# A decoder step on one core: column-tiled sample attention, softplus with one table set, and the tail's additions on TensorE

## The chip, the cores and the metric

The kernel runs on one core of one Trainium2 chip; the other seven are idle. The metric is the device time of one execution in microseconds, the median of several. Everything is float32.

## The reference: what is computed

One layer of a decoder, for two groups of requests that share weights: a prompt of 1024 positions and 8 sequences of 8 new positions each with 2048 cached ones. Cut to what matters here:

```python
def sb_attend(q, k, v, q_pos, k_pos, bias):                   # stick-breaking attention, 8 heads of 128
    z = q.k * SB_SCALE + bias                                  # per head
    causal = k_pos[None, :] < q_pos[:, None]
    log_fail = jnp.where(causal, jax.nn.log_sigmoid(-z), 0.0)  # = -softplus(z)
    log_a = z + lax.cumsum(log_fail, axis=3, reverse=True)
    a = jnp.exp(jnp.where(causal, log_a, -jnp.inf))
    return jnp.einsum('bhqk,bkhd->bqhd', a, v)

def peer(x, wq, subkeys, u_tab, v_tab):                        # 16384 one-neuron experts, blocks of 128 rows
    ...                                                        # idx: 8 heads x top 16 = 128 experts per token
    g = jax.nn.softmax(top, axis=-1)
    hid = jnp.einsum('thkd,td->thk', u_tab[idx], xb)
    act = g * jax.nn.gelu(hid)
    return jnp.einsum('thk,thkd->td', act, v_tab[idx])
```

The layer is: input projection; three branches (spatial gating, stick-breaking attention, softmax attention into 256 memory tokens); their gated sum; a projection and LN1; then PEER and LN2. For the sample group the stick-breaking attention runs over pages of a cache, found through a page table.

## The kernel before, in words

The 1024 prompt rows are tiles 0 to 7 of 128 rows; the 64 sample rows are tile 8, held twice (in partitions 0 to 63 and 64 to 127) so that its 128 experts are handled as two halves of 64. Tiles are processed in three groups (`GROUPS`): tiles 0 and 1, tiles 2 to 4, tiles 5 to 8. Each group runs through the stages `project`, `local_branches`, `attend_prompt`, (in the third group) `attend_sample`, `gated_sum`, `mix_and_norm`, `route`, with a meeting of all engines but GpSimd between stages. `route` writes the scores from which PEER picks its experts.

PEER (class `Peer`) runs beside this on VectorE, ScalarE, GpSimd and the DMA engines, one group behind. For each tile there are 32 units of 4 rows; a "row" here is one expert of each of the 128 tokens: a gather of 128 x 2048 floats (1 MB; the expert's u and v side by side) into one of 8 buffers `row` (issued by GpSimd, L1566, with the indices copied four at a time into `staged`, L1577). VectorE takes the dot product of the u half with x1 (`dot`, L1754), ScalarE takes the gelu of four of them (L1654), VectorE weighs them (`weigh`, L1760) and adds each v half, times its coefficient, into y (`add`, L1770). The additions of unit j - 1 stand between the dots of unit j. `added` is the semaphore that frees a buffer: a gather waits until the row 8 before it has been added. The top-k of the next tile (class `TopK`, L1356 to L1434) is strewn between these steps (`EARLY_PARTS`; for tiles 1 and 4, whose successors' scores come late, all in the last quarter: `LATE_PARTS`). After a tile's last addition VectorE does LN2 (`norm`), and ScalarE stores it and sets y to alpha times the next x1.

In the front, `Background` hands out PEER's steps: `shares` says how many steps each stage takes, and the stage calls `bg.vector` and `bg.scalar` at fixed places in its own loops. The limit for the third group is tile 4's unit 24. What is left then, eight units of tile 4, tiles 5 to 7 and the half tile 8, is done by `Peer.rest`, 480 rows in all, with TensorE idle. I call this the tail, and its part from tile 5 on is where the change acts. The last tile's gather starts only after VectorE has moved the indices of its second half (`halved`), which it does after tile 7.

`attend_prompt` takes (head, query tile, 512 keys) pieces, 16, 32 and 48 in the three groups, four in flight. Softplus is max(x, ln(1 + exp(min(x, 40)))) with x = z + bias: VectorE `cap` (L628), ScalarE exp (L662) and ln (L664), VectorE max (L638), a scan for the running sum (L643), a subtraction (L648), ScalarE exp (L669), transposes on TensorE (L594), a copy (L676), the products with V (L603). Exp and ln come from different table sets as the kernel is compiled, so each piece has two ACT_TABLE_LOADs, listed under the lines of the instructions that need them.

`attend_sample` goes through the 8 sequences; per sequence the memory branch, then a block of the 8 new keys ("n"), then four chunks of four pages (512 keys). For z, the weights are the 8 queries of one head set into 64 columns (`qpad`, otherwise zero), so that eight products, one for each head, add up in 64 partitions (head, query) (L1213). The attention weights are transposed (L1195, `aT`), and for each page all 64 (head, query) columns are multiplied by all of V, 1024 wide (L1202); from that 64 x 1024 result, eight products with `sel` pick each head's own block (L1220). K and V chunks are double-buffered; the SyncE queue loads a K chunk when z two chunks before is done and a V chunk when the sum two chunks before is done, in that order. The `unwaited` increments (`apart`) only keep two waits from being put into one instruction.

## Time and profile before

| | us |
|---|---|
| median of 3 runs | 5219.49 (5214.43 to 5241.15) |
| the profiled execution | 5217.44 |
| its span | 5215.6 |
| VectorE busy | 3676.9 |
| TensorE busy (matmul) | 2732.2 |
| GpSimd busy | 1502.4 |
| ScalarE busy | 1161.1 |

PE is TensorE's matmuls, PEld its weight loads, DVE VectorE, ACT ScalarE, POOL GpSimd, SP SyncE. In the forty slices a digit is the busy share in tenths, PEclk the granted clock of TensorE in tenths of full speed. A row of busy times by stage is: stretch from:to, its length, then for PE, PEld, DVE, ACT and POOL the busy us and the number of instructions begun (x), then the granted clock, the mean busy share of the 16 DMA engines and GB/s. A row of a group by line is: line, engine, operation, output<-inputs, shapes, count | busy us, mean ns of one | us that the engine was idle just before them, and what ended most of it. A row in order of time is: start us, length us, engine, line, operation, and in brackets the idle time before it. A float32 product on TensorE shows as two MATMUL records. Times of stages: the first `attend_prompt` lies at 235 to 308 us, the second at 990 to 1190, the third at 2085 to 2405, `attend_sample` at 2412 to 3123, the end of the front at 3700.

### The profile page before, as it was taken

The numbers are of one execution on the slowest core, as the hardware profiler recorded it, in microseconds if no ns is written. First come the engines' busy times: TensorE is split into PE (matmuls) and PEld (weight loads), VectorE is DVE, ScalarE is ACT, GpSimd is POOL, SyncE is SP. The second block draws the span as 40 slices with busy tenths as digits, with TensorE's granted clock in tenths as the row PEclk, the third lists the DMA queues.
The fourth block names the chain that finished last, engine by engine and source line by source line (L and its number), as shares of the span: only waits on it lengthen the run. The fifth ranks groups of instructions, "written<-read, shape, count | busy, mean of one in ns | idle before, by whom it ended". The sixth has DMA issues, their size and how long they took to land. (4 is left out here: it accounts for less than half of the span.)

```text
span 5215.6 us, 35243 instructions
## 1 busy us (share of the span) xinstructions
PE 2732.2 (52%) x8368; PEld 1495.1 (29%) x8368; DVE 3676.9 (70%) x6451; ACT 1161.1 (22%) x1815; POOL 1502.4 (29%) x1385
## 2 busy tenths in 40 slices
PE   8678884457866983456898978977300000000000
PEld 6466642344533332343232323433200000000000
DVE  0111367895766888896454546877799989989988
ACT  0330101582211102695343431211000000000000
POOL 0000033232322343111111112323244444445544
PEclk9789996568978995677898988988655555555555
DMA  5234499778888998657889878989689899899898
GB/s 203 94 133 161 153 379 338 249 254 330 347 345 330 364 389 307 218 195 285 334 320 352 312 279 327 372 337 382 249 305 363 330 355 353 339 358 364 337 353 321
DMA packets 311553, 1579.54 MB, mean 303 GB/s; under 512 B 36407, under 2 KB 95851, under 8 KB 155630
## 3 DMA queue, kind: packets, MB, share of 16 engines
q0 software_dynamic: 158288, 1151.42, 58.3%
q1 hardware_dynamic: 122558, 377.48, 19.2%
q10 hardware_dynamic: 30560, 49.03, 2.5%
q8 instruction: 50, 0.82, 0.1%
q14 instruction: 97, 0.79, 0.0%
HBM read 1526.55 MB, written 50.99 MB: 302 GB/s over the span
## 5 line engine op out<-in xcount | busy, mean ns | idle before, releaser
L1566 POOL DMA_INDIRECT peer_row<-in_peer_uv,peer_staged x1088 | 1344.5, 1236 | 2966.8 <-DVE peer_y L1770 2777.1
L1754 DVE SCALAR_TENSOR_TENSOR peer_row<-peer_row,peer_x 128x1024 f32<-128x1024 f32 x1088 | 1326.5, 1219 | 279.7 <-DMA peer_row<-in_peer_uv,peer_staged 225.4
L1770 DVE SCALAR_TENSOR_TENSOR peer_y<-peer_row,peer_coef,peer_y 128x1024 f32<-128x1024 f32 x1088 | 1391.4, 1279 | 0.2
L1654 ACT ACTIVATE peer_coef<-peer_hid 128x4 f32<-128x4 f32 x272 | 55.8, 205 | 2303.5 <-DVE peer_row L1754 2302.1
L243 PE MATMUL pr_b<-pr_xT,pr_w 128*128 128x256 f32 (+2 forms) x1152 | 390.7, 503 | 106.5 <-DMA pr_xT<-in_xT 76.7
L814 PE MATMUL gs_gp<-gs_xT,gs_w 128*128 128x256 f32 (+2 forms) x1152 | 392.9, 495 | 52.1 <-DMA gs_w<-in_w_gate 47.9
L243 PEld LDWEIGHTS pr_b<-pr_xT,pr_w 128*128 128x128 f32 x1152 | 226.0, 197 | 269.8 <-issue 178.8
L814 PEld LDWEIGHTS gs_gp<-gs_xT,gs_w 128*128 128x128 f32 x1152 | 223.1, 194 | 210.4 <-issue 144.2
L1213 PE MATMUL sa_z<-sa_kc,sa_qpad 128*64 128x512 f32 x512 | 258.4, 664 | 32.5 <-DMA sa_kc<-in_cache_k 32.5
L824 PE MATMUL gs_bp<-gs_brT,gs_w 128*128 128x256 f32 (+2 forms) x768 | 265.7, 495 | 18.2 <-DMA gs_brT<-scratch_mT 13.3
L1003 PE MATMUL rt_b<-mg_zT,rt_w 128*128 128x256 f32 (+2 forms) x768 | 256.2, 498 | 31.9 <-DMA rt_w<-in_w_q 31.9
L1202 PE MATMUL sa_o<-sa_vc,sa_aT 128*64 128x512 f32 x512 | 230.0, 603 | 15.1 <-ACT sa_aT L1311 15.1
L594 PE MATMUL at_aTp<-at_ident,at_soft 128*128 128x128 f32 x288 | 73.5, 382 | 229.6 <-ACT at_soft L669 229.6
L243 PE MATMUL pr_b<-pr_w,pr_xT 128*128 128x512 f32 x432 | 188.7, 598 | 8.9 <-ACT pr_st L284 8.9
L1003 PEld LDWEIGHTS rt_b<-mg_zT,rt_w 128*128 128x128 f32 x768 | 149.6, 195 | 137.9 <-issue 65.1
L1559 POOL DMA_DIRECT2D peer_score<-scratch_scores x9 | 5.0, 555 | 632.5 <-SPq L1948 627.3
L824 PEld LDWEIGHTS gs_bp<-gs_brT,gs_w 128*128 128x128 f32 x768 | 147.3, 193 | 125.7 <-issue 79.1
L922 PE MATMUL mx_mp<-mx_w,mg_zT 128*128 128x512 f32 x288 | 135.0, 630 | 56.0 <-DMA mx_w<-in_w_out 51.6
L434 DVE BATCH_NORM_STATS2 lb_stats<-lb_gv 128x6 f32<-128x512 f32 x9 | 6.2, 689 | 198.7 <-DMA lb_uT<-scratch_uT 198.7
L1577 POOL COPY peer_staged<-peer_index 128x4 uint32 x272 | 145.2, 534 | 2.9 <-POOL peer_index L1590 1.0
L1213 PEld LDWEIGHTS sa_z<-sa_kc,sa_qpad 128*64 128x64 f32 x512 | 75.5, 152 | 206.6 <-issue 205.8
L1654 ACT ACT_TABLE_LOAD x102 | 130.9, 1283 | 15.6 <-DVE peer_out L730 6.9
(199 smaller groups left out, 3682.8 us busy)
## 6 DMA issues: line engine op xcount, KB each, us to landing
sa_kc<-in_cache_k SPq DMA_DIRECT2D x128, 512.0 KB, 8.4
sa_vc<-in_cache_v SPq DMA_DIRECT2D x128, 512.0 KB, 7.4
pr_w<-in_w_in SPq DMA_DIRECT2D x27, 2048.0 KB, 11.0
gs_w<-in_w_gate SPq DMA_DIRECT2D x36, 1024.0 KB, 9.6
rt_w<-in_w_q SPq DMA_DIRECT2D x24, 1024.0 KB, 8.5
peer_row<-in_peer_uv,peer_staged POOLq DMA_INDIRECT x1088, 7.7
gs_w<-in_w_br SPq DMA_DIRECT2D x24, 512.0 KB, 5.3
gs_w<-in_w_br SPq DMA_DIRECT2D x12, 1024.0 KB, 7.8
```

What stands on the lines that cost most here:

```text
L243: last = pe.matmul(out, lhsT(k), rhs(k), start=k == 0, stop=k == KD - 1)
L814: last = pe.matmul(gate_ps[j % 2][:, 0:n], wbuf[ug % 3][:, k, mf * P:(mf + 1) * P], xT[:, k, c0:c0 + n], start=k == 0, stop=k == KD - 1)
L824: last = pe.matmul(branch_ps[j % 2][:, 0:n], wbuf[ub % 3][:, k, mf * P:(mf + 1) * P], brT[:, KOFF[b] + k, c0:c0 + n], start=k == 0, stop=k ...
L922: last = pe.matmul(mix_ps[j % 4][:], zT[:, k, n * P:(n + 1) * P], w[:, c, k, :], start=k == 0, stop=k == KD - 1)
L1003: last = pe.matmul(bank[j % 4][:, 0:n], wbuf[u % 3][:, k, b * P:(b + 1) * P], xT[:, k, c0:c0 + n], start=k == 0, stop=k == KD - 1)
L1202: last = pe.matmul(o_ps[:, hf * 512:(hf + 1) * 512], aT[s][:, k * R:(k + 1) * R], vc[s][:, k, hf * 512:(hf + 1) * 512], start=False, stop= ...
L1213: last = pe.matmul(z[s][:], qpad[:, h * R:(h + 1) * R], kc[s][:, :, h * P:(h + 1) * P], start=h == 0, stop=h == HEADS - 1)
L1566: pool.indirect_dma_start(out=self.row[b][:], out_offset=None, in_=dr["peer_uv"], in_offset=bass.IndirectOffsetOnAxis(ap=self.staged[slot] ...
L1577: pool.tensor_copy(self.staged[s][:], self.index[:, bass.ds((i * self.BLOCK + s) * ROWS, ROWS)])\
L1654: act.activation(self.coef[:, c], self.hid[:, c], ACT.Gelu_apprx_tanh).then_inc(self.gelued, 1)
L1754: v.scalar_tensor_tensor(out=self.row[b][:, 0:D], in0=self.row[b][:, 0:D], scalar=1.0, in1=self.x1[:], op0=ALU.mult, op1=ALU.mult, accum_o ...
L1770: v.scalar_tensor_tensor(out=self.y[:], in0=self.row[b][:, D:2 * D], scalar=self.coef[:, col:col + 1], in1=self.y[:], op0=ALU.mult, op1=AL ...
```

## The change

Three edits in one.

*Softplus.* It becomes max(x, 0) + ln(1 + exp(-|x|)), with -|x| made as z - 2 max(x, 0) and the bias added by the exp. VectorE does `rectify` and `fold` in place of the minimum and the maximum; the scan adds both its operands. ScalarE loads the table set that holds exp and ln once at a stage's start, and again after each place at which a background step worked.

*Sample attention.* 128 partitions in place of 64: four strips of 32 partitions, each with two heads (16 queries and 16 unused). The product of a head goes to its strip's columns only, and V is multiplied only by the two heads that own those 256 columns.

*Tail.* From tile 5 on, ScalarE makes a diagonal matrix from each coefficient column, and TensorE multiplies it with the v half of the row, adding up in PSUM over a whole tile; `norm` adds the two halves to y. The ring of rows grows from 8 to 16 buffers, x1 has a second one, GpSimd stages 32 indices at a time, and the loops over tiles on VectorE and ScalarE are written out.

```diff
@@ attend_prompt @@
-                v.tensor_scalar(soft[k % RING][:, 0:n], z[k % RING][:, 0:n], bias[:, h:h + 1], CAP,
-                                ALU.add, ALU.min).then_inc(capped, 1)
+                v.tensor_scalar(positive[k % RING][:, 0:n], z[k % RING][:, 0:n], bias[:, h:h + 1], 0.0,
+                                ALU.add, ALU.max).then_inc(rectified, 1)
+            def fold(k):
...
+                v.scalar_tensor_tensor(out=soft[k % RING][:, 0:n], in0=positive[k % RING][:, 0:n], scalar=-2.0,
+                                       in1=z[k % RING][:, 0:n], op0=ALU.mult, op1=ALU.add).then_inc(folded, 1)
...
+                if k + 2 < N:
+                    rectify(k + 2)
                 v.wait_ge(logged, 2 * k + 2)
-                v.scalar_tensor_tensor(out=sf, in0=zz, scalar=b, in1=sf, op0=ALU.add,
-                                       op1=ALU.max).then_inc(softened, 1)
-                if k + 2 < N:
-                    cap(k + 2)
...
-                v.tensor_tensor_scan(out=total[:, ::-1], data0=one[:].to_broadcast([P, n]), data1=sf[:, ::-1],
-                                     initial=0.0 if is_first else sums[(k - 1) % 2][:, 0:1], op0=ALU.mult,
+                v.tensor_tensor_scan(out=total[:, ::-1], data0=positive[k % RING][:, 0:n][:, ::-1], data1=sf[:, ::-1],
+                                     initial=0.0 if is_first else sums[(k - 1) % 2][:, 0:1], op0=ALU.add,
                                      op1=ALU.add).then_inc(softened, 1)
...
+                if k + 2 < N:
+                    fold(k + 2)
...
-                act.activation(sf, sf, ACT.Exp).then_inc(logged, 1)
+                act.activation(sf, sf, ACT.Exp, bias=bias[:, h:h + 1]).then_inc(logged, 1)
...
+            def beside(i):
+                if bg.scalar(act, "prompt", i, 2 * N):
+                    act.preload_act_table_set(EXP_AND_LN)
@@ attend_sample (HH = 2 heads in each of HJ = 4 strips of W = 32 partitions) @@
-                    for h in range(HEADS):
-                        last = pe.matmul(z[s][:], qpad[:, h * R:(h + 1) * R], kc[s][:, :, h * P:(h + 1) * P],
-                                         start=h == 0, stop=h == HEADS - 1)
+                    for hh in range(HH):
+                        for j in range(HJ):
+                            h = HH * j + hh
+                            last = pe.matmul(z[s][W * j:W * (j + 1), :], qpad[:, j, hh, :],
+                                             kc[s][:, :, h * P:(h + 1) * P], start=hh == 0, stop=hh == HH - 1)
...
                     for k in range(CHUNK_PAGES):
-                        for hf in range(2):
-                            last = pe.matmul(o_ps[:, hf * 512:(hf + 1) * 512], aT[s][:, k * R:(k + 1) * R],
-                                             vc[s][:, k, hf * 512:(hf + 1) * 512], start=False,
+                        for j in range(HJ):
+                            last = pe.matmul(o_ps[W * j:W * (j + 1), :], aT[s][:, k * P + W * j:k * P + W * (j + 1)],
+                                             vc[s][:, k, HH * P * j:HH * P * (j + 1)], start=False,
                                              stop=c == NCH - 1 and k == CHUNK_PAGES - 1)
...
-                for h in range(HEADS):
-                    last = pe.matmul(fin_ps[:, 0:R], osb[:, h * P:(h + 1) * P], sel[:, h, :], start=h == 0,
-                                     stop=h == HEADS - 1)
+                for hh in range(HH):
+                    last = pe.transpose(fin_ps[:, hh * P:(hh + 1) * P], osb[:, hh * P:(hh + 1) * P], ident[:])
@@ Peer.norm @@
+        if n >= self.tail:
+            v.wait_ge(self.y_set, n + 1 if self.units_of(n) == UNITS else n + 2)
+            for hf, part in enumerate(self.y_ps[(n - self.tail) % 2]):
+                c = slice(hf * 512, (hf + 1) * 512)
+                v.tensor_tensor(self.y[:, c], self.y[:, c], part[:], op=ALU.add).then_inc(self.topped, 1)
+            v.wait_ge(self.topped, 2 * (n - self.tail) + 2)
@@ Peer.rest, tiles 5 to 8 (RING = 16, STAGE = 32) @@
+            def block_of_rows(n, i, half, first_block):
+                pool.tensor_copy(staged[half][:], self.index[:, bass.ds((2 * i + half) * self.STAGE, self.STAGE)])\
+                    .then_inc(staging, 1)
...
+                    if not first_block or at >= self.RING:
+                        pool.wait_ge(self.added, added_through(r - self.RING))
...
+                    pool.indirect_dma_start(
+                        out=row[at % self.RING][:], out_offset=None, in_=dr["peer_uv"],
...
+            for n, units in tiles:
+                pool.wait_ge(self.picked, self.KSTEP * n + self.KSTEP)
+                if n == last:
+                    pool.wait_ge(self.halved, 1)
...
+        @block.tensor
...
+                        pe.wait_ge(diaged, r - nth(first, 0, 0) + 1)
+                        for hf, part in enumerate(self.y_ps[(n - first) % 2]):
+                            done = pe.matmul(part[:], diag[r % (2 * ROWS)][:],
+                                             row[place(j, k)][:, D + hf * 512:D + (hf + 1) * 512],
+                                             start=j == 0 and k == 0, stop=j == units - 1 and k == ROWS - 1)
+                        done.then_inc(self.added, 1)
...
+            def diagonals(n, j):
+                act.wait_ge(self.weighted, UNITS * n + j + 2)
+                for k in range(ROWS):
+                    r = nth(n, j, k)
+                    act.wait_ge(self.added, added_through(r - 2 * ROWS))
+                    act.activation(diag[r % (2 * ROWS)][:], ident[:], ACT.Copy,
+                                   scale=self.coef[:, ROWS * j + k:ROWS * j + k + 1]).then_inc(diaged, 1)
...
+            for n, units in tiles:
+                following = self.parts(n)
+                for j in range(units):
+                    if j or n > first:
+                        diagonals(*((n, j - 1) if j else (n - 1, UNITS - 1)))
+                    act.wait_ge(self.dotted, nth(n, j, 0) + 3 * ROWS)
...
+                    act.activation(self.coef[:, c], self.hid[:, c], ACT.Gelu_apprx_tanh).then_inc(self.gelued, 1)
+                    if j == 1:
+                        self.finish_tile(act, n - 1)
+                        self.store_tile(act, n - 1, n)
...
+            def step(n, j, k):
...
+                dot(n, j, k)
+                if k == 0:
+                    self.weigh(v, *((n, j - 1) if j else (n - 1, UNITS - 1)))
+                if n == first and j == 0:
+                    self.add(v, n - 1, UNITS - 1, k)
+                self.next_rounds(ROWS - k)
...
+                if j == 1:
+                    self.norm(v, n - 1)
```

## Rows read from the trace of the kernel before

**Rows 1.** the page's forty slices: TensorE, its clock, the DMA engines
```profile
PE   8678884457866983456898978977300000000000
...
PEclk9789996568978995677898988988655555555555
DMA  5234499778888998657889878989689899899898
```

**Rows 2.** busy time by stage (windows)
```profile
235.00:308.00 73.00, 37.29 (x152) 32.21 (x152) 27.01 (x64) 63.96 (x112) 0.00 (x0) 0.57 0.17 51
990.00:1190.00 200.00, 102.08 (x402) 78.48 (x401) 189.39 (x285) 163.64 (x234) 61.31 (x52) 0.63 0.71 247
2085.00:2405.00 320.00, 170.41 (x727) 126.37 (x726) 279.35 (x400) 254.81 (x345) 62.35 (x65) 0.72 0.61 209
2412.00:3123.00 711.00, 609.77 (x1640) 210.83 (x1640) 365.40 (x701) 252.44 (x352) 105.78 (x103) 0.89 0.85 324
...
3837.00:5196.00 1359.00, 0.00 (x0) 0.00 (x0) 1251.09 (x2123) 48.02 (x138) 652.62 (x564) 0.50 0.93 352
```

**Rows 3.** groups of instructions by line, tail
```profile
L1566 POOL DMA_INDIRECT peer_row<-in_peer_uv,peer_staged x448 | 580.2, 1295 | 686.1 <-DVE peer_y L1770 588.0 <-POOL peer_staged L1577 81.3 <-issue 16.7
L1770 DVE SCALAR_TENSOR_TENSOR peer_y<-peer_row,peer_coef,peer_y 128x1024 f32<-128x1024 f32 x450 | 576.1, 1280 | 0.0
L1754 DVE SCALAR_TENSOR_TENSOR peer_row<-peer_row,peer_x 128x1024 f32<-128x1024 f32 x450 | 549.7, 1221 | 97.7 <-DMA peer_row<-in_peer_uv,peer_staged 79.0 <-DMA peer_x<-scratch_x 15.2
```

**Rows 4.** two stretches of 20 us inside the tail (windows)
```profile
4200.00:4220.00 20.00, 0.00 (x0) 0.00 (x0) 19.09 (x29) 0.33 (x2) 11.13 (x10) 0.50 1.01 407
...
4640.00:4660.00 20.00, 0.00 (x0) 0.00 (x0) 19.25 (x45) 3.24 (x5) 6.70 (x7) 0.50 0.76 290
```

**Rows 5.** DMA counts and issues, tail
```profile
DMA packets 66234, 478.12 MB, mean 352 GB/s; under 512 B 7361, under 2 KB 7361, under 8 KB 8385
...
peer_row<-in_peer_uv,peer_staged POOLq DMA_INDIRECT x448, 7.5
```

**Rows 6.** groups by line, sample attention
```profile
L1213 PE MATMUL sa_z<-sa_kc,sa_qpad 128*64 128x512 f32 x512 | 258.4, 664 | 32.5 <-DMA sa_kc<-in_cache_k 32.5
...
L1303 ACT ACT_TABLE_LOAD x40 | 51.3, 1283 | 0.7
...
L1263 DVE TENSOR_TENSOR_SCAN sa_loga<-sa_one,sa_first,sa_soft 64x512 f32<-64x512 f32 x32 | 41.2, 1286 | 1.1
...
L1255 DVE TENSOR_SCALAR sa_soft<-sa_z,sa_bias 64x512 f32<-64x512 f32 x32 | 23.7, 742 | 138.2 <-PE sa_z L1213 138.2
```

**Rows 7.** TensorE in order of time, one z chunk and one V chunk
```profile
2639.64 7.03 PE L1213 MATMUL sa_z<-sa_kc,sa_qpad 128*64 128x512 f32 x16
...
2647.54 7.08 PE L1202 MATMUL sa_o<-sa_vc,sa_aT 128*64 128x512 f32 x16 [0.47 <-ACT sa_aT L1311]
```

**Rows 8.** DMA count, sample attention
```profile
DMA packets 52215, 230.23 MB, mean 324 GB/s; under 512 B 6571, under 2 KB 6571, under 8 KB 41707
```

**Rows 9.** groups by line, third prompt attention
```profile
L664 ACT ACT_TABLE_LOAD x48 | 61.6, 1283 | 0.9
...
L638 DVE SCALAR_TENSOR_TENSOR at_soft<-at_z,at_bias,at_soft 128x512 f32<-128x512 f32 (+2 forms) x48 | 32.6, 679 | 12.5 <-ACT at_soft L664 12.5
```

**Rows 10.** groups by line, first prompt attention
```profile
L584 PE MATMUL at_z<-at_kh,at_qh 128*128 128x128 f32 x32 | 11.1, 450 | 25.8 <-DMA at_vh<-out_v 25.8
...
L594 PE MATMUL at_aTp<-at_ident,at_soft 128*128 128x128 f32 x24 | 8.7, 430 | 15.9 <-ACT at_soft L669 15.9
```

**Rows 11.** TensorE in order of time: four records cold, eight warm
```profile
2691.87 3.42 PE L1163 MATMUL sa_m<-sa_mv,sa_probT 128*32 128x512 f32 x4 [0.31 <-ACT sa_probT L1289]
...
3228.42 3.60 PE L824 MATMUL gs_bp<-gs_brT,gs_w 128*128 128x512 f32 x8
```

**Rows 12.** GpSimd in order of time, a gather issued without a wait
```profile
5011.82 0.94 POOL L1566 DMA_INDIRECT peer_row<-in_peer_uv,peer_staged  x1 [0.30 <-issue]
```

**Rows 13.** VectorE in order of time, the last four additions
```profile
5197.40 5.25 DVE L1770 SCALAR_TENSOR_TENSOR peer_y<-peer_row,peer_coef,peer_y 128x1024 f32<-128x1024 f32 x4
```

More of the change, by code:

```diff
@@ L49 @@
 NEG = -1e30
-CAP = 40.0
 GATE_W = 256
@@ L150, in scalar @@
     def scalar(self, act, stage, i, places):
-        self.peer.scalar(act, self.steps(stage, i, places), self.limit)
+        return self.peer.scalar(act, self.steps(stage, i, places), self.limit)
     def vector(self, v, stage, i, places):
@@ L517, in attend_prompt @@
         bias = ph.sb("bias", [P, HEADS])
-        one = ph.sb("one", [P, 1])
+        positive = [ph.sb(f"positive{i}", [P, 512]) for i in range(RING)]
         qh = [ph.sb(f"qh{i}", [P, tiles * P]) for i in range(HR)]
@@ L694, in _ @@
                     soften(k + 1)
-                bg.scalar(act, "prompt", 2 * k, 2 * N)
+                beside(2 * k)
                 weigh(k)
@@ L700, in _ @@
                     keep(k - 2)
-                bg.scalar(act, "prompt", 2 * k + 1, 2 * N)
+                beside(2 * k + 1)
             copy(N - 1)
@@ L1490, in __init__ @@
     def __init__(self, sem, dr, ph, n_tiles, late):
-        self.dr, self.n_tiles, self.late = dr, n_tiles, late
+        self.dr, self.n_tiles, self.late, self.tail = dr, n_tiles, late, max(late) + 1
         self.lng = ph.sb("lng", [P, D])
@@ L1592, in tile @@
             apart(pool, dr["unwaited"])
-            if following and not late:
+            if not late:
                 load_score(pool, n + 1)
@@ L1610, in _ @@
             n = 0
-            for stop in sorted({0, last, *self.late}):
+            for stop in sorted({0, *self.late}):
                 if stop - n > 1:
@@ L1859, in _ @@
+            diagonals(last, tiles[-1][1] - 1)
             self.scalar_close(act)
@@ L1862, in _ @@
         def _(v):
-            n0 = -(-self.v_at // per_tile)
-            self.vector(v, per_tile, n0 * per_tile)
-            with v.Fori(n0, last) as n:
-                for j in range(UNITS):
-                    for k in range(ROWS):
-                        self.vector_step(v, n, j, k, True, EARLY_PARTS)
-            rows, second = self.HALVES[1]
-            v.wait_ge(self.picked, self.KSTEP * self.n_tiles)
-            v.tensor_copy(self.index_next[rows, 0:self.TKN // 2], self.index_next[rows, second]).then_inc(self.halved, 1)
@@ L1872, in _, with dot @@
-            for j in range(self.units_of(last)):
-                for k in range(ROWS):
-                    self.vector_step(v, last, j, k, True, None)
-            self.vector_close(v)
+            def dot(n, j, k):
+                v.wait_ge(row_loaded[place(j, k)],
+                          16 * ((nth(n, j, k) - nth(first, 0, 0)) // self.RING + 1))
+                if j == 0 and k == 0:
+                    v.wait_ge(self.x1_loaded, 16 * n + 16)
+                col = ROWS * j + k
+                u = row[place(j, k)][:, 0:D]
+                v.scalar_tensor_tensor(out=u, in0=u, scalar=1.0, in1=self.x1_of(n)[:], op0=ALU.mult, op1=ALU.mult,
+                                       accum_out=self.hid[:, col:col + 1]).then_inc(self.dotted, 1)
@@ new lines, in _ @@
+            self.vector(v, per_tile, first * per_tile)
+            for n, units in tiles:
+                if n == last:
+                    rows, second = self.HALVES[1]
+                    v.wait_ge(self.picked, self.KSTEP * self.n_tiles)
+                    v.tensor_copy(self.index_next[rows, 0:self.TKN // 2], self.index_next[rows, second])\
+                        .then_inc(self.halved, 1)
+                for j in range(units):
+                    for k in range(ROWS):
+                        step(n, j, k)
@@ L1880 @@
+            self.weigh(v, last, tiles[-1][1] - 1)
+            self.norm(v, last)
 GROUPS = (
@@ L1952, in build @@
                         gate.close(block)
-                peer.rest(block)
+                with (tail_ph := Phase(nc, "tail")).ctx:
+                    peer.rest(block, sem_of(own, "tail", lasting), tail_ph)
 def kernel(**inputs):
```

316 lines of the change are left out of this document (207 added, 109 removed).

## The prediction

> **What bounds the kernel now.** I read the page's forty slices first [rows 1], then the busy time by stage [rows 2], then in each stage the waits, the groups by line and the DMA counts. The profiled execution took 5217.4 us, its span is 5215.6 us, and the median of the three timed runs is 5219.5 us: I sum against the execution's own time, and the 2 us between it and the median need no correction.
>
> The slices show no single bound: TensorE is full in some stages of the front and absent from the last ten slices, where the DMA engines are at 8 and 9 tenths. So each part of the change is priced in its own stage.
>
> *Tail.* From 3837 us, when the first rows of tile 5 are fetched, to 5196 us, the last dot product, lie 1359 us with 448 expert rows: 3.03 us a row. VectorE is busy 92% of that, the DMA engines 93%, at 352 GB/s [rows 2, 3, 5]. The gathers spend 588 us waiting until an addition (L1770) frees one of the eight row buffers, and VectorE waits 79 us for rows to land [rows 3]. So it is a loop of two nearly full resources, closed by a short ring.
>
> *Sample attention.* 711 us for 8 sequences, 89 us each, TensorE busy 86% at a clock of 0.89, DMA at 0.85 [rows 2]. VectorE waits 138 us for the scores z, TensorE 32.5 us for K pages [rows 6]: TensorE is the bound here. Of the 89 us about 30 go to z and 28 to the sums over V, 16 records each per chunk, 7.03 and 7.08 us [rows 7], four chunks a sequence.
>
> *Prompt attention.* Three stages of 73, 200 and 320 us [rows 2]. ScalarE loads two tables for each piece, 1.28 us each [rows 9]. In the second and third, VectorE is busy 95% and 87%: the third holds about 20 us at its start in which TensorE waits for the first keys. In the first, where no PEER work runs beside it, ScalarE is busy 64 of 73 us.
>
> **The change, part by part.**
>
> *1. The tail's additions on TensorE.* Removed from VectorE: 448 additions of 1.28 us, 576 us [rows 3]. What is left on VectorE is 1251 − 576 = 675 us, half of the stage, so it no longer bounds it. Added on ScalarE: 448 diagonals of 128 x 128; it is busy 48 of 1359 us now, and even at 1 us each they fit. Added on VectorE: two additions from PSUM per tile, eight in all, at the 0.68 us of a 512-wide operation that reads PSUM [rows 9]: 5 us, hidden. Added on TensorE: two products of 128 x 512 for a row, four records. Four such records took 3.42 us at 1.2 GHz; eight took 3.60 us at 2.4 GHz, so four 1.80 us [rows 11]. GpSimd issues without a wait every 0.94 + 0.30 us [rows 12], under half of the row time: no bound, and the ring of 16 makes its wait for `added` reach sixteen rows back.
>
> What is late next is the DMA. At the present share of 0.93 the stage holds 1359 x 0.93 = 1264 us of full DMA time; 478.1 MB in that time is 378 GB/s [rows 2, 5], and a single stretch shows 407 at a share of 1.01, while one with the top-k's wide operations falls to 290 GB/s at 0.76 [rows 4]. The deeper ring bridges those dips: a row is held for its unit's remaining dots, the gelu and its product, some 16 us or six rows at 2.8 us each, so about ten stay for transfers, and one takes 7.5 us from issue to landing [rows 5]. One gap stays: the last tile's gather still waits for `halved`, which follows tile 7's last dot (8 us). The two x1 buffers hide loads that cost 15 us now; in a stage bound by the DMA that is not a further gain. I take 1265 us, the gap paid by stretches above 378 GB/s: 94 us less. The ends: 0, if the share cannot rise, and 478.1/0.407 = 1175 us plus the gap, 176 us less. TensorE has 2.8 us for a row: enough at 2.4 GHz, too little at 1.2, but then it never stops, and in the slices where TensorE is busy 8 or 9 tenths the clock is at 8 or 9 tenths too, and at 5 where it idles [rows 1].
>
> At the end, four additions of 1.3 us after the last dot become four diagonals, four rows of product at 1.2 to 2.4 GHz (7 to 14 us) and two PSUM additions; 5 us become about 8 to 14 [rows 11, 13]. I take 3 us more, with 9 as the end. The stretch from 3700 to 3837 us, the rest of tile 4 with the whole top-k of tile 5, keeps its old code: 0.
>
> The Trainium skill (DMA: Bandwidth & Descriptors, Specifications) gives a limit of about 358 GB/s of HBM for a core. By it the tail would need 478.1/0.358 = 1335 us and gain only 24. The trace disagrees: 407 GB/s stands in a 20 us stretch of just these gathers [rows 4], though with seven cores idle.
>
> *2. Column tiling in the sample stage.* z: eight products on 64 columns of weights become eight on 32, in four column groups. V sums: eight of 512 wide per chunk become sixteen of 256: the same columns streamed. If groups do not run side by side TensorE's time stays (14 us a chunk); if all four do, it falls to 3.5. Each float32 product is two records in this trace (512 records for 256 products [rows 6]), and the second of a pair must follow the first in its group, while queues are in order; then only neighbours overlap, and I take half: 7 us a chunk. At either value the stage is bound by something else: 7 x 4 us and the 31 us of a sequence that TensorE now spends outside z and V sums, its idle time included, are 59 us.
>
> The Trainium skill (TensorE: Matmul & The Clock Gate, Packing small matmuls) reports 2.38 times for three column tiles of 32; no operation of the trace before shows two groups at once. By it the chunk is at 6 us or less, and the forecast is unchanged, but it speaks against the rival in which nothing overlaps.
>
> Next in line are the chain over VectorE and ScalarE, and the DMA. Chain for a chunk: three operations of 0.74 and a scan of 1.29 [rows 6], a copy and the semaphores between, and what the background doesn't cover of ScalarE's two, about 6 us; background of 10 rows and top-k share, about 3 us for each of 11 places; 10 us a chunk, 40 for four, 12 for the memory branch with its 3 us of background, 8 for the block of new keys, 4 at the end: 67 us. DMA: 230.2 MB in the stage [rows 8]; 711 us x 0.85 = 604 us at full share, 76 us a sequence. The DMA ends last. With K and V each double-buffered, 8 MB ahead, I take a share of 0.95: 604/0.95 = 636 us, 75 us less. Ends: 10 (only the table loads) and 107.
>
> *3. Softplus with one table set.* Removed: two loads a piece, 96 pieces, and two or three a block in the sample stage [rows 6, 9]; added: one preload behind each background gelu. VectorE's count stays: `rectify` reads PSUM like the old minimum, `fold` like the old maximum, the scan is taken as unchanged (1.29 us for 512 [rows 6], twice the time of a plain operation, so its recurrence sets it and not a second operand; end: 10% more, +10 us over all). Third stage: VectorE waits 12.5 us for ScalarE [rows 9]: 12 gained, end 18. Second: VectorE is full for 189 of 200 us [rows 2]; 6 gained. First: TensorE waits 25.8 us for head loads and 15.9 for weights [rows 10]; the loads are issued only after a head's last sum, so they stay, and 10 are gained, end 16. Together 28; ends 10 and 40. In the sample stage the loads lie in the chain, already counted.
>
> Sum: 5217.4 − 94 + 3 − 75 − 28 = 5023 us.
>
> **The rivals.**
> - *The DMA is already at its ceiling.* For: 0.93 share, 352 GB/s. Against: stretches of 0.76 beside others at 1.01 [rows 4]. The tail gains nothing, the sample stage falls to some 665 us at that rate: 5217 + 3 − 46 − 28 = 5146. The Trainium skill's 358 GB/s, cited above, would make it 24 less, 5122.
> - *Column groups do not overlap.* For: nothing in the trace shows it. Sample stage −10: 5217 − 91 − 28 − 10 = 5088.
> - *All goes at the best rate.* Tail −176, sample −107, prompt −40: 4897.
> - *TensorE becomes the tail's bound* (the other side). Its bursts of four rows with gaps between keep it at 1.2 GHz, as the 0.50 to 0.60 slices beside partly busy ones suggest. 448 x 3.42 = 1532 us, 173 more than now: 5217 + 173 + 7 − 75 − 28 = 5294, slower. It decides only if a row costs over 3.03 us on average, thus if three quarters of the rows run at 1.2 GHz. Against: at 1.2 GHz four rows take 13.7 us, longer than the 11 us in which four rows arrive, so it would be full without pause, and where it is full the clock rises.
>
> **Chances.** Forecast 0.60; DMA ceiling 0.12; no overlap 0.11; best rate 0.11; TensorE bound 0.06. Faster by over 0.5% (26 us, about what the measurement tells from nothing) 0.91; within it 0.03, a mixture of the ceiling with a part of the last case; slower 0.06. The range reaches down halfway to the best case and up to the no-overlap and most of the ceiling case: 4940 to 5130.
>
> **What would show it.** Right: DMA share 0.97 or more from tile 5's first gather to the end, VectorE there near half busy, waiting mostly for row landings; a row every 2.8 us; the PE clock in the tail's slices clearly over 0.5. Sample stage of 620 to 660 us, with TensorE waiting for K pages. Hardly any ACT_TABLE_LOAD at the attention's lines, prompt stages near 63, 194 and 308 us. Wrong: gathers waiting for TensorE's sums; z groups still at 7 us a chunk; a DMA share that stays at 0.93 with VectorE idle.

## The result

Four runs of the changed kernel took 4842.91 to 4853.59 us, median 4846.27; four of the kernel before, on the same chip, 5199.99 to 5241.15, median 5216.96. The ratio is 0.929, 95% interval 0.925 to 0.933. The forecast was 5023 us with a range of 4940 to 5130: the sign was right, the size too small by 177 us.

The profiled execution has a span of 4841.2 us, 374 us less than before (the rows of before beside it are [rows 1] to [rows 5]). The changed kernel's slices first: TensorE, its clock, the DMA engines, what they moved.

```profile
PE   8679786455987687446455556985904777777776
...
PEclk9789898566998899567666667997957998989989
DMA  5343489777989899866799998998879999999988
GB/s 212 103 138 144 161 326 372 284 251 283 360 329 374 313 369 399 295 221 223 287 412 408 407 399 307 378 360 326 351 247 372 421 421 421 421 421 421 421 359 335
```

In the last ten slices TensorE now works, and the clock is at 8 or 9 tenths in nine of them; seven slices in a row stand at 421 GB/s. Of the forty slices of the kernel before none is above 389 GB/s, and its best stretch of 20 us had 407 [rows 4]. By stage (the changed kernel's windows, same columns as [rows 2]):

```profile
235.00:292.00 57.00, 32.77 (x152) 29.61 (x152) 25.06 (x64) 24.29 (x80) 0.00 (x0) 0.68 0.21 64
970.00:1170.00 200.00, 97.27 (x390) 74.02 (x390) 183.63 (x276) 90.34 (x172) 58.78 (x52) 0.62 0.75 263
2050.00:2370.00 320.00, 170.45 (x736) 127.55 (x736) 281.15 (x417) 145.12 (x258) 71.18 (x66) 0.69 0.64 220
2382.00:2941.00 559.00, 295.07 (x2025) 103.52 (x2014) 362.29 (x717) 166.88 (x286) 98.01 (x103) 0.67 1.00 401
3520.00:3652.00 132.00, 0.00 (x0) 0.00 (x0) 118.78 (x299) 3.46 (x10) 46.18 (x41) 0.50 0.70 245
3652.00:4818.00 1166.00, 864.24 (x1772) 357.53 (x1773) 750.70 (x1693) 190.65 (x583) 521.13 (x470) 0.90 0.99 412
```

The tail (last row) takes 1166 us where it took 1359 [rows 2]. Between the same two events, the first gather of tile 5 and the end of the last dot product, it is 1162.9 us after 1358.6, so 196 of the 374 us. The sample stage takes 559, from the first product z to the last copy; between the same two events it was 689, so 130. The first product z of the sample stage comes 50 us earlier. Of these, 40 were won inside the three prompt stages: from a stage's first product z to its last copy of an output they take 53.6, 203.4 and 262.8 us after 71.0, 207.0 and 281.7. The other 10 lie between these stages. The end takes 3 back. The fifth row, tile 4's last eight units, is old code, and waits for VectorE as before.

The tail's groups (by line), and the time from a gather's issue to its landing, which was 7.5 us [rows 5]:

```profile
L1968 PE MATMUL tail_y<-tail_row,tail_diag 128*128 128x512 f32 x876 | 424.2, 642 | 130.9 <-ACT tail_diag L1981 130.9
L1927 POOL DMA_INDIRECT tail_row<-in_peer_uv,tail_staged x224 | 253.3, 1131 | 281.0 <-PE tail_y L1968 245.0 <-issue 36.0
L2019 DVE SCALAR_TENSOR_TENSOR tail_row<-tail_row,peer_x 128x1024 f32<-128x1024 f32 x128 | 156.6, 1223 | 103.6 <-DMA tail_row<-in_peer_uv,tail_staged 103.3
L1981 ACT ACTIVATE tail_diag<-tail_ident,peer_coef 128x128 f32<-128x128 f32 x444 | 141.8, 390 | 265.9 <-DVE peer_coef L1795 265.9
```
```profile
DMA packets 66470, 479.92 MB, mean 412 GB/s; under 512 B 7392, under 2 KB 7392, under 8 KB 8416
...
tail_row<-in_peer_uv,tail_staged POOLq DMA_INDIRECT x224, 26.0
```

VectorE waits for rows to land, in this group as in the others: the transfers are the bound. A gather takes 26 us, not because the transfers got slower but because about ten are under way: 26 us at one landing per 2.6 us (1166 us for 448 rows; 2.5 where the rate is full).

The sample stage: one group of TensorE by line, then one z chunk and two V chunks in order of time, then the clock while the z chunk, and the one of [rows 7], ran (windows, of the changed kernel and of the one before).

```profile
L1234 PE MATMUL sa_z<-sa_kc,sa_qpad 128*32 128x512 f32 x512 | 105.9, 972 | 131.1 <-DMA sa_kc<-in_cache_k 131.0
```
```profile
2435.51 1.93 PE L1221 MATMUL sa_o<-sa_vc,sa_aT 128*32 128x256 f32 x32 [0.69 <-ACT sa_aT L1341]
...
2604.27 3.64 PE L1234 MATMUL sa_z<-sa_kc,sa_qpad 128*32 128x512 f32 x16
...
2612.76 3.59 PE L1221 MATMUL sa_o<-sa_vc,sa_aT 128*32 128x256 f32 x32 [0.69 <-ACT sa_aT L1341]
```
```profile
2604.20:2608.00 3.80, 3.71 (x20) 0.59 (x16) 3.77 (x8) 2.87 (x5) 1.82 (x2) 0.50 1.04 420
2435.50:2437.40 1.90, 1.89 (x32) 0.94 (x32) 1.90 (x3) 1.85 (x3) 0.00 (x0) 1.00 0.98 395
```
```profile
2639.60:2646.60 7.00, 7.00 (x17) 2.06 (x16) 4.70 (x12) 0.63 (x1) 0.94 (x1) 1.00 0.96 339
```

The 7.03 us of [rows 7] were taken at a granted clock of 1.00 (2.4 GHz). The changed kernel's chunks come in two lengths: 3.6 us at a clock of 0.50 (1.2 GHz), and 1.9 us at 1.00, as in the V chunk at 2435.51. At the same clock a chunk thus went from 7.0 us to 1.9, by a factor of 3.7: all four column groups run side by side. But TensorE now stops often, the clock of the stage fell from 0.89 [rows 2] to 0.67, and most chunks run at the lower level. Together z and the sums over V keep TensorE busy for 202 us instead of 488, 6.3 us a chunk instead of 15.3. TensorE waits 131 us for K pages instead of 32.5 [rows 6].

### The profile page after: what moved, and what is told of

Its sections match the earlier page's. It is cut to its first block and busy times, and to the rows that moved or that the text cites. A ratio compares the mean times of both kernels' runs of the same rounds, so it can differ in the third digit from the quotient of the medians.

```text
span 4841.2 us, 38032 instructions
## 1 busy us (share of the span) xinstructions
PE 3289.7 (68%) x10576; PEld 1748.2 (36%) x10576; DVE 3157.7 (65%) x6031; ACT 993.4 (21%) x2018; POOL 1372.4 (28%) x1287
## 5 line engine op out<-in xcount | busy, mean ns | idle before, releaser
L1600 POOL DMA_INDIRECT peer_row<-in_peer_uv,peer_staged x640 | 776.8, 1214 | 2112.2 <-DVE peer_y L1805 2013.4
L1789 DVE SCALAR_TENSOR_TENSOR peer_row<-peer_row,peer_x 128x1024 f32<-128x1024 f32 x640 | 779.9, 1219 | 183.4 <-DMA peer_row<-in_peer_uv,peer_staged 151.3
L1805 DVE SCALAR_TENSOR_TENSOR peer_y<-peer_row,peer_coef,peer_y 128x1024 f32<-128x1024 f32 x640 | 817.9, 1278 | 0.0
L1968 PE MATMUL tail_y<-peer_row,tail_diag 128*128 128x512 f32 x896 | 441.2, 650 | 308.5 <-ACT tail_diag L1981 308.5
L1968 PE MATMUL tail_y<-tail_row,tail_diag 128*128 128x512 f32 x896 | 432.8, 641 | 130.9 <-ACT tail_diag L1981 130.9
L1968 PEld LDWEIGHTS tail_y<-peer_row,tail_diag 128*128 128x128 f32 x896 | 181.7, 208 | 567.2 <-issue 384.8
L1927 POOL DMA_INDIRECT peer_row<-in_peer_uv,tail_staged x224 | 259.3, 1158 | 307.1 <-PE tail_y L1968 237.0
L1927 POOL DMA_INDIRECT tail_row<-in_peer_uv,tail_staged x224 | 253.3, 1131 | 281.0 <-PE tail_y L1968 245.0
L1968 PEld LDWEIGHTS tail_y<-tail_row,tail_diag 128*128 128x128 f32 x896 | 179.4, 205 | 383.6 <-issue 212.8
L2019 DVE SCALAR_TENSOR_TENSOR peer_row<-peer_row,peer_x 128x1024 f32<-128x1024 f32 x128 | 156.4, 1223 | 113.0 <-DMA peer_row<-in_peer_uv,tail_staged 105.7
L2019 DVE SCALAR_TENSOR_TENSOR tail_row<-tail_row,peer_x 128x1024 f32<-128x1024 f32 x128 | 156.6, 1223 | 103.6 <-DMA tail_row<-in_peer_uv,tail_staged 103.3
L595 PE MATMUL at_aTp<-at_ident,at_soft 128*128 128x128 f32 x288 | 70.8, 371 | 198.5 <-ACT at_soft L678 198.5
## 6 DMA issues: line engine op xcount, KB each, us to landing
pr_w<-in_w_in SPq DMA_DIRECT2D x27, 2048.0 KB, 10.9
```

The costliest lines, as they stand in the source:

```text
L1600: pool.indirect_dma_start(out=self.row[b][:], out_offset=None, in_=dr["peer_uv"], in_offset=bass.IndirectOffsetOnAxis(ap=self.staged[slot] ...
L1789: v.scalar_tensor_tensor(out=self.row[b][:, 0:D], in0=self.row[b][:, 0:D], scalar=1.0, in1=self.x1[:], op0=ALU.mult, op1=ALU.mult, accum_o ...
L1805: v.scalar_tensor_tensor(out=self.y[:], in0=self.row[b][:, D:2 * D], scalar=self.coef[:, col:col + 1], in1=self.y[:], op0=ALU.mult, op1=AL ...
L1927: pool.indirect_dma_start(out=row[at % self.RING][:], out_offset=None, in_=dr["peer_uv"], in_offset=bass.IndirectOffsetOnAxis(ap=staged[ha ...
L1968: done = pe.matmul(part[:], diag[r % (2 * ROWS)][:], row[place(j, k)][:, D + hf * 512:D + (hf + 1) * 512], start=j == 0 and k == 0, stop=j ...
L2019: v.scalar_tensor_tensor(out=u, in0=u, scalar=1.0, in1=self.x1_of(n)[:], op0=ALU.mult, op1=ALU.mult, accum_out=self.hid[:, col:col + 1]).t ...
```

## The experiments

Theory A says that the number of rows under way sets the tail's DMA rate; theory B that VectorE's additions slowed the transfers, and their removal made them faster. Rates and shares of the tail below are of the window 3700 to 4800 us; each run is set against runs of the kernel before on its own chip.

**t_depth8, t_depth10, t_depth12: how far back a gather waits.**
```
-    if not first_block or at >= self.RING:
-        pool.wait_ge(self.added, added_through(r - self.RING))
+    if not first_block or at >= 8:                             # or 10, 12
+        pool.wait_ge(self.added, added_through(r - 8))
```


> The changed kernel, but GpSimd may fetch a row only when the row eight before it is summed; additions stay on TensorE. Theory A (rows in flight set the DMA rate): four to five of eight buffers are held by the unit in work, about three rows are in flight, each row takes 2.9 to 3.1 us again, the tail is 1300 to 1390 us, the whole 4980 to 5070 us; bytes per second divided by the DMA share falls back to about 375 GB/s. Theory B (VectorE's additions slowed the transfers, and their removal is what made them faster): the rate per share stays near 420 GB/s, rows stay near 2.5 us, the whole is under 4900 us.

> The same with twelve rows instead of sixteen. Theory A: about seven in flight, 2.5 to 2.6 us a row, 4850 to 4900 us. Theory B: no difference from sixteen, 4846 us within 10.

> The changed kernel with ten rows instead of sixteen. Theory A (rows in flight; eight gave 2.98 us a row, twelve the full 2.5): the knee lies between, 2.5 to 2.65 us a row, 4850 to 4910 us. If it were a matter of even and odd groups of four rather than of rows in flight, ten would do as eight does, 5050 us or more.

Measured: 5089 us with eight (ratio 0.975, 0.972 to 0.978), 4865 with ten (0.932, 0.927 to 0.936) and 4841 with twelve (0.9285, 0.925 to 0.932). Their windows, in the order 8, 10, 12:
```profile
3700.00:4800.00 1100.00, 763.08 (x1417) 310.72 (x1415) 603.46 (x1410) 144.08 (x455) 403.30 (x370) 0.86 0.89 341
```
```profile
3700.00:4800.00 1100.00, 828.70 (x1695) 342.10 (x1694) 703.20 (x1608) 182.17 (x556) 494.85 (x442) 0.92 0.99 409
```
```profile
3700.00:4800.00 1100.00, 844.80 (x1720) 348.41 (x1718) 702.30 (x1593) 179.81 (x557) 500.09 (x449) 0.91 1.00 413
```
and their landings, with eight (two lines, for the two names of buffers), with ten and with twelve rows:
```profile
tail_row<-in_peer_uv,tail_staged POOLq DMA_INDIRECT x179, 7.7
peer_row<-in_peer_uv,tail_staged POOLq DMA_INDIRECT x176, 8.4
```
```profile
tail_row<-in_peer_uv,tail_staged POOLq DMA_INDIRECT x213, 10.9
```
```profile
tail_row<-in_peer_uv,tail_staged POOLq DMA_INDIRECT x216, 16.0
```
With eight rows the rate is 341 GB/s although VectorE adds nothing: theory B falls. Landing time over time per row gives the rows under way: 8.0/3.1 = 2.6 with eight, 10.9/2.6 = 4.2 with ten, 16/2.5 = 6.3 with twelve, 26/2.6 = 10 with sixteen. From 4.2 on the rate is full or nearly so; beyond, only the landing gets later. In each case five to six rows are held and not under way, as the prediction had it. Theory A's own number missed for twelve rows (it expected a few us more than sixteen; there theory B's number, no difference, is the one that came) and just missed for eight, 19 us outside. What parts the theories is the run with eight.

**t_dveadd: sixteen rows, additions on VectorE.** The diagonals, TensorE's products and the PSUM additions are out, and in their place stands, one unit behind the dots:
```
+    v.scalar_tensor_tensor(out=self.y[:], in0=row[place(j, k)][:, D:2 * D],
+                           scalar=self.coef[:, col:col + 1], in1=self.y[:],
+                           op0=ALU.mult, op1=ALU.add).then_inc(self.added, 1)
```


> The changed kernel with its ring of sixteen rows, but the late tiles' additions stay on VectorE as in the kernel before. Theory A: VectorE becomes the bound with its 1250 us; the tail takes 1265 to 1290 us instead of 1359, the whole 4935 to 4975 us, and while the transfers run the rate per share is 410 to 421 GB/s. Theory B: the rate per share stays near 378 GB/s beside the additions, the tail 1320 us or more, the whole 5000 us or more.

Measured: 4944 us (0.947, 0.945 to 0.950). One stretch of 50 us, and the window:
```profile
3750.00:3800.00 50.00, 0.00 (x0) 0.00 (x0) 49.97 (x107) 1.03 (x5) 23.28 (x19) 0.50 1.01 421
...
3700.00:4800.00 1100.00, 0.00 (x0) 0.00 (x0) 1088.01 (x1914) 42.36 (x120) 502.31 (x409) 0.50 0.95 374
```
VectorE is busy 49.97 of 50 us, about half of it with additions, and the transfers run at 421 GB/s beside it: there is no contention to remove. Over the window VectorE is the bound, 99% busy.

**p_front: the fourth cell.** The changed front with the old tail, ring of eight and additions on VectorE (Peer's methods and `rest` as before).

> The changed kernel with the tail of the kernel before: ring of eight, additions on VectorE. It is the fourth cell beside ring eight with TensorE's additions (5089 us), ring sixteen with VectorE's (4944) and ring sixteen with TensorE's (4846). If the parts of the change do not touch each other: 5217 less what the sample and prompt parts gave alone (123 and 32 to 50), 5045 to 5060 us. Then with a ring of eight TensorE's additions make the tail slower by 30 to 45 us, and their gain exists only behind the deeper ring. If the loss at eight came from something else in that version, this cell is at 5089 or above.

Measured: 5041 us (0.967, 0.962 to 0.971), 4 us below the expected range. All four cells have one front:

| additions on | ring of 8 | ring of 16 |
|---|---|---|
| VectorE | 5041 us (351 GB/s) | 4944 (374) |
| TensorE | 5089 (341) | 4846 (414) |

Alone, TensorE's additions cost 48 us; behind the deeper ring they give 98. Alone, the ring gives 97; together 195. The upper left cell differs from the others in more than its column and row say: it alone has one x1 buffer and stages four indices at a time, and its gathers wait 66 us for staged indices. So the 48 and the 97 hold the effect of these two edits as well; the ring's 243 us with TensorE's additions (5089 to 4846) and the additions' 98 behind the deeper ring do not.

Why TensorE's additions cost time with eight rows was not tested. The freed VectorE is not the bound there (603 of 1100 us). A buffer's round is eight row times, 24.8 us against 24.1 in p_front. The landing takes 8.0 us of it against 7.2, the rest, from the landing to the buffer's next gather, 16.8 against 16.9: by these medians a row is not held longer, it lands later. In a stretch at 4200 us the gathers of t_depth8 start in fours, 1.2 to 2.4 us from one to the next and 6 to 8 us to the next four, as TensorE's sums free the buffers; those of p_front start singly, 2.2 to 4.6 us apart. That the bunching makes the landings later is likely, and not shown.

**p_tail, p_sample, p_prompt: one part at a time**, on the kernel before.

> Of the change only the tail's part (additions on TensorE, sixteen rows, two buffers for x1); prompt and sample attention as before. If the parts do not touch each other it is 191 us (194 less 3 at the end) under the kernel before: 5026 us within 10. If part of the tail's gain came from the state in which the front leaves the queues it differs by more than 15. By the prediction's price it would be 5126.

> Of the change only the sample stage's part (column groups and the new softplus there); prompts and tail as before. If the parts do not touch each other: the 130 us by which the stage shrank between the two traces, 5087 us within 10. By the prediction's price (75) it would be 5142.

> Of the change only the prompts' softplus; sample stage and tail as before. If the parts do not touch each other: 50 us less (17.6, 8.8 and 24.2 in the three stages), 5167 us within 10. By the prediction's price (28) it would be 5189.

Measured: 5017 us (0.962, 0.959 to 0.965), 5083 (0.976, 0.973 to 0.980) and 5180 (0.994, 0.992 to 0.996): 199, 123 and 32 us less by their ratios. The sum is 354, the whole 371; the 17 us between lie within the intervals, each 10 to 20 us to a side. So no part was seen to help or hinder another. The prompts' part alone gave 32 us, near the forecast, and not the 50 by which the two profiled executions differ up to the sample stage. The stages themselves agree: in p_prompt's trace they take 54.7, 203.4 and 262.7 us, 39 less than before, against 40 in the changed kernel. What differs lies outside the edited stages.

**pr_loads: the prompts' table loads put back.**
```
     act.activation(sf, sf, ACT.Exp, bias=bias[:, h:h + 1]).then_inc(logged, 1)
+    act.preload_act_table_set("exp_and_others")
     act.wait_ge(logged, 2 * k + 1)
+    act.preload_act_table_set(EXP_AND_LN)
```


> The changed kernel with two table loads of 1.28 us put back between the exponential and the logarithm of every prompt piece, as many as before, VectorE's new order kept. If the loads made the prompts' gain: 45 to 55 us more, 4896 us, and the three stages at 73, 200 and 320 us again. Rival (VectorE's new order, which rectifies two pieces ahead and frees z earlier, made half of it): 20 to 30 us more, 4871 us.

Measured: 4895 us (0.939, 0.935 to 0.943), 48 more than the changed kernel. The first product z of the sample stage is at 2434.5 us, against 2381.9 without the loads and 2432.4 before. The three stages take 70.8, 210.1 and 284.7 us, as long as before (71.0, 207.0 and 281.7) or up to 3 us longer. So with the loads back nothing of the gain is left that VectorE's new order could have made. One reservation: both loads stand between exp and ln here, and in the kernel before one of the two stood in front of an exp. Here they cost 46 us in the stages, and taking them out in the change won 40. How much of the rest between p_prompt's 32 us and these 48 is noise stays open; the former's median stands on runs from 5164 to 5191.

**s_softonly: the sample stage's softplus alone**, without column groups.

> Of the change only the new softplus in the sample stage; products on 64 columns without column groups, all else as before. If TensorE bounds the stage and only the loads in its chain go (the prediction's price): 10 us less, 5207 us. Rival (TensorE and the chain over VectorE and ScalarE take turns, so that the 80 loads of 1.28 us at the attention's lines, 103 us, shorten the stage by about half of them): 40 to 60 us less, 5160 us.

Measured: 5210 us (0.9998, 0.998 to 1.002), at most 10 us; the stage takes 685.5 us where it took 688.9. In the window 2425 to 3115 us 59 of the 80 loads at the attention's lines are gone, and VectorE waits longer for z, 157 us instead of 138 [rows 6]:
```profile
L1257 DVE TENSOR_SCALAR sa_positive<-sa_z,sa_bias 64x512 f32<-64x512 f32 x32 | 23.7, 741 | 157.2 <-PE sa_z L1216 157.2
```
What the chain saves VectorE spends waiting for TensorE, and the rival of this run falls.

**s_order: groups one after another instead of in turn.**
```
-    for hh in range(HH):
-        for j in range(HJ):
+    for j in range(HJ):
+        for hh in range(HH):
```
and the same exchange (j outside k) for the sums over V.

> The changed kernel with the two loops over the sample stage's products exchanged: all products of one column group behind each other, then the next group's, instead of the four groups in turn; same products, same count. If records of one group follow each other and TensorE takes its queue in order, only the neighbours at a change of group overlap: the sixteen records of z take 6 to 14 us instead of 3.64, the thirty-two over V likewise, TensorE bounds the stage again, and it is 60 to 200 us longer: 4906 us or more. If the order does not matter: 4846 within 10.

Measured: 4867 us (0.933, 0.929 to 0.937), between the two numbers expected. Its TensorE in order of time, and the clock during the last of the three lines:
```profile
2614.95 3.66 PE L1234 MATMUL sa_z<-sa_kc,sa_qpad 128*32 128x512 f32 x16
...
2623.43 6.42 PE L1221 MATMUL sa_o<-sa_vc,sa_aT 128*32 128x256 f32 x31 [0.69 <-ACT sa_aT L1341]
...
2633.06 4.59 PE L1221 MATMUL sa_o<-sa_vc,sa_aT 128*32 128x256 f32 x32 [0.69 <-ACT sa_aT L1341]
```
```profile
2633.00:2637.70 4.70, 4.59 (x32) 2.39 (x32) 3.44 (x11) 4.13 (x6) 0.36 (x2) 1.00 1.02 379
```
A miss: z, with four records of a group behind each other, overlaps as before (3.66 us at a clock of 0.50, and 1.94 at 1.00 elsewhere). The V sums, with eight, take 4.59 us at a clock of 1.00 where the changed kernel takes 1.93 at that clock, 2.4 times as long; the 6.42 us ran at 0.66. The order matters here for the longer series, and the DMA-bound stage hides most of it: 20 us between the medians, which the two intervals do not part.

**s_halfbytes: half of every K and V page.** The other half of the columns stays zero and is left out of the sum.
```
-    sp.dma_start(kc[s][:, k, :], dr["cache_k"][bass.ds(reg, 1)]
+    sp.dma_start(kc[s][:, k, 0:512], dr["cache_k"][bass.ds(reg, 1), :, 0:512]
```


> The changed kernel, but in the sample stage only the first half of every K and V page's columns is fetched (the other half stays zero, so that part of the sum is left out): half the page bytes, same instructions on all engines. Theory D (the DMA bounds the stage): it gets shorter until the chain over VectorE and ScalarE binds; by the prediction's price of that chain, 67 us a sequence, 536 us instead of 577, the whole 4805 us; if the chain was priced too high, down to 450 us and 4720. Rival (the chain already bounds it): within 10 us of the changed kernel.

Measured: 4794 us (0.920, 0.916 to 0.924). The stage takes 505 us instead of 559:
```profile
2382.00:2887.00 505.00, 286.93 (x2028) 105.03 (x2022) 361.27 (x717) 167.09 (x286) 99.44 (x103) 0.69 0.85 314
```
The DMA bounded it. 505 us are 63 a sequence, where the prediction priced the chain over VectorE and ScalarE at 67. But TensorE still waits 67 us for K pages in this run, half of the 131 before, so 63 us is what the chain takes at most; its own length is not shown. Here the share is 0.85 at 314 GB/s: the share cannot be read as a part of the full rate.

**b_halved, b_both: a faster version.** The first makes the copy of the index halves as soon as tile 7's unit with the picks' last part is done; the second also gives TensorE the additions of tile 4's last eight units.
```
+    if n == last - 1 and ("experts",) in parts:
+        v.tensor_copy(self.index_next[rows, 0:self.TKN // 2], self.index_next[rows, second])
```


> The changed kernel, with the copy of the index halves moved from the end of tile 7 to the unit in which its picks are done, so that the last tile's gather follows without a gap. Theory A (the tail runs at the transfers' full rate but for this gap: 50 us at a share of 0.73 and 50 at 0.95): 14 to 16 us less, 4831 us, and no window of the tail below 1.00 before the end. Rival (the last tile is bound by the sums behind the gather, the gap is made up later): within 5 us of the changed kernel, 4846.

> The same, and tile 4's last eight units (32 rows, with tile 5's whole top-k beside them; 132 us in which VectorE is busy 119 and the DMA engines 0.70) add on TensorE too. If VectorE bounds that stretch: 32 additions of 1.28 us go, 41 us; VectorE keeps 78, the old ring of eight at 3.0 to 3.2 us a row makes it about 100: 30 us less than the version before it, 4800 us. Rival (its ring of eight and the picks in their order set it): less than 12 us.

Measured: 4835 us (0.928, 0.924 to 0.932; runs 4832 to 4844) and 4822 (0.925, 0.921 to 0.929; runs 4809 to 4829). The window 4580 to 4680, of the changed kernel and of b_halved:
```profile
4580.00:4680.00 100.00, 70.69 (x145) 28.88 (x144) 50.48 (x99) 17.91 (x51) 41.72 (x40) 0.91 0.84 346
```
```profile
4580.00:4680.00 100.00, 76.00 (x154) 31.35 (x153) 56.43 (x107) 22.89 (x60) 42.24 (x39) 0.90 1.01 421
```
The gap is gone; the spans differ by 11 us of the 14 to 16 expected, the intervals alone do not part them. b_both's runs all lie below the changed kernel's (its fastest was 4843), though they ran on another chip and the intervals of the ratios still overlap: 24 us between the medians, 13 of it from the second edit. Expected were 30, and its rival said less than 12, so the rival came nearer. Tile 5's index is ready at 3638.0 us, against 3649.0 in b_halved. That stretch keeps the old ring of eight, and its gathers now wait 49.7 us for TensorE's sums:
```profile
3520.00:3652.00 132.00, 63.34 (x112) 26.05 (x112) 97.08 (x284) 13.47 (x39) 48.00 (x48) 0.70 0.79 297
```
```profile
L1601 POOL DMA_INDIRECT peer_row<-in_peer_uv,peer_staged x32 | 37.5, 1172 | 71.9 <-PE tail_y L1972 49.7 <-DVE peer_y L1806 17.6 <-issue 3.8
```
VectorE is busy 97 of 132 us there and no longer the bound; the gathers wait for the ring, as in t_depth8.

## Why the prediction was wrong, step by step

*The failed step: "1359 x 0.93 = 1264 us of full DMA time; 478.1 MB in that time is 378 GB/s".* It read the busy share as a part of the full rate. The full rate is 421 GB/s: it stands flat over seven slices, and at a share of 1.01 in t_dveadd as well. With 2.6 rows under way (t_depth8) the engines count as busy 0.89 of the time at 341 GB/s, so 383 "at full share"; the 378 was such a number. By the measured rate the stage needs 478.1/0.421 = 1136 us. The 100 us around the gap of `halved` run at 346 GB/s and the first 48 at 381, which costs 18 and 5 us more, and the whole is 1166. The prediction's lower end, from a 20 us stretch at 407 GB/s [rows 4], gave 1175: the row that was right was in hand, and the mean over a starved stretch was preferred. The tail so gave 196 us instead of 94: 102 us too few in the forecast.

*The page that was cited.* The prediction cited the Trainium skill's limit of about 358 GB/s (DMA: Bandwidth & Descriptors, Specifications). The runs go 63 GB/s above it. The same page of the Trainium skill (DMA: Bandwidth & Descriptors, Bandwidth) has 425 GB/s for a transfer of 16 MB on one core with its neighbour idle and names 435 as the ceiling of the ports; the trace agrees with that, at 421 in gathers of 1 MB with ten under way. The figure for this case was there, and the other one was weighed.

*Ring, gap, TensorE and ScalarE in the tail.* Six rows held, ten under way: right. A row every 2.8 us: 2.6. Products 1.80 us a row: 864/448 = 1.93. Diagonals at most 1 us: 0.39. TensorE waits for diagonals and its clock is 0.90 all the same, so the rival on the other side did not come. One sign that the prediction named for being wrong did appear, gathers that wait for TensorE's sums: 245 us in the line above and 237 in the one for the other buffers. It was a poor sign: a ring with ten rows under way is full whenever the DMA is the bound. The prediction never asked what each half of this part does alone; the table of four cells shows that TensorE's additions lose without the deeper ring.

*End:* 3 us more; 3.3 measured, from the end of the last dot.

*Sample stage:* 75 forecast, 123 (p_sample alone) to 130 (the stage in the two traces) measured. Right: DMA-bound, TensorE waiting for K pages, the softplus alone at 10 or less. The chain's price of 67 us was too high, if by little: the chain takes 63 or less, and the listed terms (40, 12, 8 and 4) add up to 64. "I take half: 7 us a chunk", for z and V together, came near the measured 6.3, but by luck. Its reason was wrong: not two groups overlap but all four, which takes 1.9 + 1.9 = 3.8 us a chunk at full clock, and the clock, which the prediction left at its old value, fell. Since the DMA ends last neither changed anything. The size is the same failed step: "604 us at full share" divided by 0.95. The 230.2 MB [rows 8] are 224.3 in the shorter stage, and at 401 GB/s they take 559. (The rival of a DMA at its ceiling has a slip too: 230.2 MB at 352 GB/s are 654 us and not 665.)

*Prompts:* 28 forecast, 32 alone (22 to 42 by the interval), 40 inside the three stages of the profiled pair (17.4, 3.6 and 18.9, where 10, 6 and 12 were forecast) and 50 up to the sample stage, 48 by putting the loads back. That the loads and not VectorE's order make the gain is shown, with the reservation above; the size was at the low end.

*Together:* the profiled execution took 4842.9 us, 180 below the forecast. The tail has 102 of them, the sample stage 55, the prompts' part 22, and 1 lies elsewhere. 157 of them are one step.

## What to carry to other kernels

A DMA busy share of 0.9 does not say that the rate is within a tenth of its limit: divide the landing time by the time per transfer, and if fewer than about four of these gathers of one megabyte are under way, ask for the rate of the best stretch, not of the mean. Where a loop closes over a ring of buffers, moving work to a free engine can cost time (48 us here) until the ring is deeper; change the ring's depth first, and test the two edits as four cells. Before two lengths of a TensorE operation are compared, read the granted clock of both. An edit in a stage takes effect only in the resource that ends last there: the sample stage's new softplus gave nothing that was measured while TensorE was the bound, and its columns gave their gain only down to the DMA's time.

## What the runs showed of the hardware

- One core, the others idle: 421 GB/s in gathers of 8 KB pieces, flat over seven slices of 121 us; 401 in the sample stage, where pages, gathers and small loads mix.
- More rows under way than about four bring no rate, only later landing: 8.0, 10.9, 16 and 26 us with rings of 8, 10, 12 and 16.
- VectorE at 49.97 of 50 us busy on SBUF did not slow the gathers: 421 GB/s.
- Sixteen records of float32 products, 512 columns each, in four column groups took 3.64 us at a granted clock of 0.50 and 1.90 at 1.00; on 64 columns of weights without groups they took 7.03 at 1.00. It did not matter whether one, or four in a row, came from the same group (1.94 us at 1.00), but with eight in a row the 32 records of the V sums took 4.59 us at 1.00 instead of 1.93.
- A scan of 512 with a tensor as its first operand took 1275 ns on 128 partitions, 1286 with a broadcast one on 64 [rows 6].
